# A mixture-of-experts block: last two experts scattered together in PSUM, and a reordered per-layer-embedding (PLE) gate

## The diff under test

Expert 31's gate-up output is turned before expert 30's down projection. The scatter results of experts 30 and 31 are accumulated in the same PSUM banks and added to `acc` once. To let the branch over extra blocks come before that, the last down projection stands in both branches. The PLE gate waits chunk by chunk (k) instead of by pairs and has another order. Its columns for the second token half are cut in pieces of 512, 256 and 256, the squares of the last piece are summed on VectorE, and one table load of the square root serves both halves.

```diff
+        fg_bc = ring[:, 10, 0:1024]
+        y_end = (ring[:, 21, 0:512], ring[:, 20, 1024:1536])
+        sel_end = [ring[:, 21, 1536 + i * T:1536 + (i + 1) * T] for i in range(2)]
         gate_s = ring[:, 8, :].rearrange("p (b n) -> p b n", b=TB)
         junk = ring[:, 9, :].rearrange("p (b n) -> p b n", b=TB)
 ...
@@ -393,8 +404,6 @@
             sp.wait_ge(dn_used, (E - 2) * 4)
             for u in range(4):
                 sp.dma_start(slot2(16 + u), two_chunks(w_ple_gate, u)).then_inc(s_ple_gate[u], 16)
-            sp.wait_ge(pproj_done, 4)
-            sp.dma_start(fg_bc, norm_final_g.partition_broadcast(P)).then_inc(s_fg, 16)
 ...
 
             for b in range(TB):
-                sp.wait_ge(fin_ready, 2 * b + 2)
+                sp.wait_ge(fin_ready[b], 2)
                 sp.dma_start(out[b * P:(b + 1) * P, :], gate_s[:, b, :]).then_inc(s_out, 16)
             sp.wait_ge(s_out, 32)
 
 ...
+            def evac_sel(n, scattered, b=4, to=sel):
                 act.wait_ge(selt_done, n + 1)
-                act.wait_ge(scat_done, 2 * n + 2)
-                act.activation(sel[:, :], bank(b)[:, 0:T], ACT.Copy).then_inc(sel_ready, 1)
-            def evac_y(n, b=7):
+                wait_pos(act, scat_done, 2 * scattered)
+                act.activation(to[:, 0:T], bank(b)[:, 0:T], ACT.Copy).then_inc(sel_ready, 1)
+            def evac_y(n, scattered, b=7, to=y_sb):
                 act.wait_ge(dn_used, n * 4 + 4)
-                wait_pos(act, scat_done, 2 * n + 2)
-                act.activation(y_sb[:, :], bank(b), ACT.Copy).then_inc(y_ready, 1)
+                wait_pos(act, scat_done, 2 * scattered)
+                act.activation(to[:, 0:BANK], bank(b), ACT.Copy).then_inc(y_ready, 1)
 
             def evac_gathered(n):
 ...
             evac_gu(E - 1)
-            evac_sel(E - 2)
-            evac_y(E - 2)
+            act.wait_ge(pproj_done, 4)
+            evac_sel(E - 2, 0, 4, sel_end[0])
+            evac_sel(E - 1, 0, 5, sel_end[1])
             sigmoid_glu(E - 1)
+            evac_y(E - 2, 0, 7, y_end[0])
+            evac_y(E - 1, 0, 0, y_end[1])
 ...
+            def sum_squares(b):
+                act.wait_ge(x2_ready, 2 * b + 2)
+                act.wait_ge(sq_ready, 4 + b)
+                squares(b, slice(0, D), 8 + b)
             gate_hi(0, 0)
             gate_hi(0, 1)
             x2_hi(0, 0)
 ...
-            gate_hi(1, 0)
-            gate_hi(1, 1)
+            for u in (1, 2):
+                for j in range(2):
+                    gate_hi(u, j)
+            sum_squares(0)
             x2_hi(1, 0)
             x2_hi(1, 1)
-            for u in (2, 3):
-                for j in range(2):
-                    gate_hi(u, j)
-            for b in range(TB):
-                act.wait_ge(x2_ready, 2 * b + 2)
-                act.wait_ge(sq_ready, 4 + b)
-                squares(b, slice(0, D), 8 + b)
+            gate_hi(3, 0)
+            gate_hi(3, 1)
+            sum_squares(1)
             for b in range(TB):
                 act.wait_ge(sq_ready, 5 + b)
 ...
                 root(b, 8 + b, 0)
+            act.activation(stat(62), stat(0), ACT.Sigmoid)
+            def sigmoid(piece):
+                b, cols = PIECES[piece]
+                act.wait_ge(rstd_ready, 3 + b)
+                act.wait_ge(gate_done, piece + 1)
+                act.activation(gate_s[:, b, cols], gate_bank(piece), ACT.Sigmoid,
+                               scale=stat(12 + b)).then_inc(gate_out, 1)
+            def square(piece):
+                b, cols = PIECES[piece]
+                act.wait_ge(x3_ready, piece + 1)
+                act.activation(junk[:, b, cols], acc[:, b, cols], ACT.Square, accum_out=stat(64 + piece)).then_inc(fin_sq, 1)
+            sigmoid(0)
+            sigmoid(1)
+            square(0)
+            square(1)
+            sigmoid(2)
+            square(2)
+            sigmoid(3)
+            square(3)
+            sigmoid(4)
+            act.activation(stat(60), stat(0), ACT.Sqrt)
             for b in range(TB):
-                act.wait_ge(rstd_ready, 3 + b)
-                for n in range(2):
-                    act.wait_ge(gate_done, 2 * b + n + 1)
-                    act.activation(gate_s[:, b, n * BANK:(n + 1) * BANK], bank(2 * b + n), ACT.Sigmoid,
-                                   scale=stat(12 + b)).then_inc(gate_out, 1)
-                act.activation(stat(60 + b), stat(0), ACT.Sqrt)
-                for n in range(2):
-                    act.wait_ge(x3_ready, 2 * b + n + 1)
-                    act.activation(junk[:, b, n * BANK:(n + 1) * BANK], acc[:, b, n * BANK:(n + 1) * BANK], ACT.Square,
-                                   accum_out=stat(16 + 2 * b + n)).then_inc(fin_sq, 1)
                 act.wait_ge(fin_sum, b + 1)
                 act.activation(stat(72 + b), stat(74 + b), ACT.Sqrt, bias=stat(0), scale=1.0 / D).then_inc(fin_sqrt, 1)
-                if b == 0:
-                    act.activation(stat(62), stat(0), ACT.Sigmoid)
+            for b in range(TB):
                 act.wait_ge(fin_rstd, b + 1)
+                act.wait_ge(fin_scaled, 2 * b + 2 if b == 0 else 5)
                 act.activation(gate_s[:, b, BANK:D], gate_s[:, b, BANK:D], ACT.Copy,
-                               scale=stat(76 + b)).then_inc(fin_ready, 1)
+                               scale=stat(76 + b)).then_inc(fin_ready[b], 1)
 
 ...
                 pe_step(e, e % 2, 16 * (e // 2 + GU_ROW), proj=e == PROJ_STEP)
             gate_up(E - 1, 1, 8 * E + 16 * (GU_ROW - 1))
             turn_sel(E - 2, E - 1)
-            down(E - 2, E - 1, 16, 0, s_dn_late)
             turn_gu(E - 1)
-            scatter(E - 2, E - 1, E)
-            pe.wait_ge(gut_read, E)
-            turn_sel(E - 1, 0, 3)
-            pe.wait_ge(hid_ready, E)
-            down(E - 1, 0, 16, 4, s_dn_last, 2)
+            turn_sel(E - 1, 0, 5)
+            down(E - 2, 0, 16, 0, s_dn_late)
 
             pe.wait_ge(lists_ready, 1)
             n_extra = pe.value_load(lists[0:1, 2 * N_EXTRA:2 * N_EXTRA + 1], min_val=0, max_val=N_EXTRA)
             with pe.If(n_extra > 0):
+                down(E - 1, 0, 16, 4, s_dn_last, 0)
+                pe.wait_ge(sel_ready, E)
+                pe.wait_ge(y_ready, E)
                 with pe.Fori(0, n_extra) as i:
                     n = i + E
 ...
+                    gather(n, 1, n - 1)
+                    turn_sel(n, n - 1)
                     turn_gathered(n)
 ...
+                    down(n, n - 1, i * 16 + 16, 4, s_dn_extra)
+                    scatter(n, n - 1, n + 1)
+                    pe.wait_ge(added, 2 * n)
+            with pe.If(n_extra < 1):
+                down(E - 1, 0, 16, 4, s_dn_last, 0)
             pe.wait_ge(sel_ready, E)
-            pe.wait_ge(added, 2 * E)
-            for b in range(TB):
+            pe.wait_ge(y_ready, E - 1)
+            pe.wait_ge(added, 2 * (E - 1))
+            def last_scatter(i, b):
                 for half in range(2):
                     s = slice(SLOTS * half, SLOTS * (half + 1))
-                    mm(bank(4 + 2 * b + half), sel[s, b * P:(b + 1) * P], y_sb[s, :], True, True).then_inc(last_scat, 1)
+                    last = mm(bank(4 + 2 * b + half), sel_end[i][s, b * P:(b + 1) * P], y_end[i][s, :], i == 0, i == 1)
+                    if i:
+                        last.then_inc(last_scat, 1)
+            last_scatter(0, 0)
+            pe.wait_ge(y_ready, E)
+            last_scatter(1, 0)
+            last_scatter(0, 1)
+            last_scatter(1, 1)
             def turn_x2(b):
                 for half in range(2):
                     pe.wait_ge(x2_ready, 2 * b + half + 1)
                     turn_x(b, range(4 * half, 4 * half + 4))
 
-            def gate(b, n, u):
-                pe.wait_ge(wpg_lo_ready, 2 * u + 2)
-                pe.wait_ge(hp_lo_ready, 2 * b + u // 2 + 1)
-                for j in range(2):
-                    last = three(bank(2 * b + n), wpg_hi[u][:, j, n * BANK:(n + 1) * BANK],
-                                 wpg_lo[u][:, j, n * BANK:(n + 1) * BANK], hp_hi[:, b, 2 * u + j, :],
-                                 hp_lo[:, b, 2 * u + j, :], u == 0 and j == 0, u == 3 and j == 1, True)
-                if u == 3:
+            def gate(piece, *ks):
+                b, cols = PIECES[piece]
+                for k in ks:
+                    pe.wait_ge(wpg_lo_ready, k + 1)
+                    pe.wait_ge(hp_lo_ready, 2 * b + k // 4 + 1)
+                    for i, (w, x) in enumerate(((wpg_hi, hp_hi), (wpg_hi, hp_lo), (wpg_lo, hp_hi))):
+                        last = mm(gate_bank(piece), x[:, b, k, :], w[k // 2][:, k % 2, cols],
+                                  k == 0 and i == 0, k == KD - 1 and i == 2)
+                if ks[-1] == KD - 1:
                     last.then_inc(gate_done, 1)
             turn_x2(0)
-            for u in range(2):
-                for n in range(2):
-                    gate(0, n, u)
+            for k in range(4):
+                gate(0, k)
```

(125 more changed lines are left out.)

## What the kernel has to compute

```python
for e in 32 experts:                       # rows xb routed to e
    gu = xb @ w_gate_up[e] + b_gate_up[e]  # 1024 x 2048
    glu, lin = min(gu[:, 0::2], 7), clip(gu[:, 1::2], -7, 7)
    hid = (lin + 1) * glu * sigmoid(1.702 * glu)
    x += scatter((hid @ w_down[e] + b_down[e]) * gate)   # 1024 x 1024
hp = rms_norm(x, norm_ple_g)
x = x + sigmoid(hp @ w_ple_gate) * (p @ w_ple_proj)      # 1024 x 1024
out = rms_norm(x, norm_final_g)
```

## The kernel as it stood

| what | value |
|---|---|
| median of 3 runs | 1127.36 us (1126.59 to 1128.06) |
| profiled execution | 1127.54 us, its span 1125.3 us |
| TensorE busy (matmuls) | 1052.2 us, 94% |
| VectorE, ScalarE busy | 367.0 us, 214.2 us |
| DMA in the middle of the span | 427 to 429 GB/s, engines 90% busy or more |
| DMA in the last two of 40 slices | 255 and 37 GB/s |
| chain that ended last | TensorE 48%, DMA 46%, VectorE 3%, ScalarE 1% |

### Its profile

The page is one execution under the profiler, slowest core; times in us unless marked ns, Lnnn a source line. Parts: engine busy times, 40 slices in busy tenths (PEclk is TensorE's granted clock), DMA queues, the critical chain, the costliest instruction groups (busy, mean ns, idle before and its releaser), DMA issues.

```text
span 1125.3 us, 13399 instructions
## 1 busy us (share of the span) xinstructions
PE 1052.2 (94%) x5392; PEld 477.4 (42%) x5392; DVE 367.0 (33%) x620; ACT 214.2 (19%) x324; POOL 21.7 (2%) x34
## 2 busy tenths in 40 slices
PE   7999999999999999999999999999999999999885
PEld 6998973333333333333333333333333333233244
DVE  5548756332222222232222222222222222122255
ACT  5346523111111111111111111111111111111027
POOL 1230000000000000000000000000000000000000
PEclk9999999999999999999999999999999999999998
DMA  8674799999999999999999999999999999999960
GB/s 322 234 301 182 291 373 412 428 427 428 429 429 428 429 429 429 429 429 429 429 427 427 429 428 429 427 429 429 428 428 429 429 429 429 427 428 427 424 255 37
DMA packets 37994, 441.08 MB, mean 392 GB/s; under 512 B 4432, under 2 KB 6352, under 8 KB 8272
## 3 DMA queue, kind: packets, MB, share of 16 engines
q1 hardware_dynamic: 37392, 438.99, 92.8%
q10 hardware_dynamic: 576, 1.72, 0.4%
HBM read 438.08 MB, written 2.62 MB: 392 GB/s over the span
## 4 chain that ended last, share of the span: by engine, by line
PE 48%; DMA 46%; DVE 3%; ACT 1%; issue 1%; SPq 0%; DVEq 0%; ACTq 0%
PE ps L693 46%; DMA ring<-in_w_down 44%; PE ps L950 1%; DMA ring<-in_w_o_pool 1%; PE ps L907 1%; DVE ring_split L1091 1%; DMA ring<-in_x_t 1%; ACT ring_split L475 1%; PE ps L914 0%; DVE sel L1085 0%; PE ps L788 0%; DVE acc L1433 0%; DVE ring L1432 0%; PE ps L829 0%; DVE ring L1104 0%
## 5 line engine op out<-in xcount | busy, mean ns | idle before, releaser
L693 PE MATMUL ps<-ring,xg 128*64 128x512 f32 x2048 | 450.9, 595 | 18.5 <-DMA ring<-in_w_gate_up 18.5
L693 PEld LDWEIGHTS ps<-ring,xg 128*64 128x64 f32 x2048 | 142.4, 137 | 323.1 <-issue 285.1
L693 PE MATMUL ps<-ring,mid 128*64 128x512 f32 x1024 | 231.2, 597 | 28.7 <-DMA ring<-in_w_down 27.1
L1292 DVE TENSOR_TENSOR xg<-ps,consts 128x512 f32<-128x512 f32 x32 | 22.1, 692 | 638.2 <-PE ps L907 638.2
L693 PEld LDWEIGHTS ps<-ring,mid 128*64 128x64 f32 x1024 | 69.7, 136 | 168.1 <-issue 120.7
L582 ACT ACTIVATE gu_sb<-ps 128x1024 f32<-128x1024 f32 x32 | 32.7, 1023 | 465.4 <-PE ps L693 465.4
L1321 DVE TENSOR_TENSOR acc<-acc,ps 128x1024 f32<-128x1024 f32 x64 | 75.0, 1214 | 0.0
L693 PE MATMUL ps<-acc_split,ring_split 128*128 128x256 f32 x384 | 70.3, 284 | 1.8 <-DVE ring L1104 1.8
L592 ACT ACTIVATE y_sb<-ps 128x512 f32<-128x512 f32 x32 | 19.1, 597 | 239.8 <-PE ps L693 239.8
L693 PE MATMUL ps<-y_sb,sel 64*128 64x512 f32 x256 | 63.6, 615 | 0.7 <-ACT y_sb L592 0.7
L693 PEld LDWEIGHTS ps<-acc_split,ring_split 128*128 128x128 f32 x384 | 60.2, 192 | 2.3 <-DVE ring L1104 2.2
(11 more groups left out here) (168 smaller groups left out, 626.1 us busy)
## 6 DMA issues: line engine op xcount, KB each, us to landing
ring<-in_w_gate_up SPq DMA_DIRECT2D x120, 2048.0 KB, 29.3
ring<-in_w_down SPq DMA_DIRECT2D x60, 2048.0 KB, 24.9
ring<-in_w_gate_up SPq DMA_DIRECT2D x16, 1024.0 KB, 10.2
ring<-in_w_in SPq DMA_DIRECT2D x15, 1024.0 KB, 5.3
ring<-in_w_down SPq DMA_DIRECT2D x8, 1024.0 KB, 30.2
ring<-in_w_out SPq DMA_DIRECT2D x4, 1024.0 KB, 4.8
ring<-in_w_ple_gate SPq DMA_DIRECT2D x4, 1024.0 KB, 33.9
ring<-in_w_o_pool SPq DMA_DIRECT2D x2, 1024.0 KB, 7.4
```

What stands on the lines that cost most here:

```text
L693: return pe.matmul(o, l, r, start=start, stop=stop, **kw)
L1292: tt(xg[:, h, :, :].rearrange("p (a c) s -> p a c s", a=2), bank(6).rearrange("p (c a s) -> p a c s", c=4, a=2), consts[:, C_FFN:C_FFN + K ...
```

## Timing with the edit

New time over old: 0.9959, so close to no change.

The changed kernel takes 1123.56 us (median of 9 runs, 1120.30 to 1124.33) against 1127.48 us (9 runs, 1126.59 to 1128.52): ratio 0.9959, 95% interval 0.9950 to 0.9967 (the two medians alone give 0.9965). It is 3.9 us faster; 8.8 us were forecast, and the time lies 0.8 us above the range. Three of the nine executions lie inside it (1120.30, 1120.99 and 1122.45 us).

A forecast was written before the change was run, and what follows sets the result against it. Transfers bound the kernel until the weights are in, then a serial end of about 40 us, where all the change acts. 4.4 + 1.8 + 2.6 = 8.8 us gain, so 1118.6 us, range 1115.3 to 1122.8.

The forecast's parts named there:

- that branch as only skipped: Branch over extra blocks: no extra block runs in this execution, so it is only skipped; no term in the sum.
- Start of the last down projection: Expert 31's down projection starts at about 1071.4 us instead of 1075.32, as its gate-up output is turned earlier.
- Start of the gate: After the last down projection: gate starts on its first chunk at about 1084.2 instead of 1088.68 us, gain 4.4.
- The gate: The gate's 96 matmuls: 256-column pieces cost half, the gap near 1097 closes; worth 1 to 2 us, 1.8 in the sum.
- the low clock at the start of the gate: First stretch of the gate, at clock 0.54: this slow start stays, no gain counted.
- The end: Behind the last matmul: last scaling about 4.1 us after TensorE instead of 7.3, outputs together cost 0.3 to 0.6; gain 2.6.
- two table loads behind the last matmul: In the 10.4 us end: two table loads and two 512-column pieces, to become one table load and one 256-column piece.
- a stall on fetched instructions: Branch now ahead of the last down projection: with low-clock waits, over 9 us lost, about 1130 us; chance of slower 0.02.

## Afterwards

### Why the prediction was wrong

**The main cause of the shortfall is a stall of TensorE at a taken branch, 2.92 us ahead of the last down projection, while a block of instructions is fetched, and the low clock that follows it.** The forecast counted that branch as only skipped, at 0 us. The change put the branch over the loop for extra blocks between the last two down projections. The product of the last swiglu was ready at 1073.11 us and the first matmul came at 1076.03; the projection took 8.74 us at a mean clock of 0.81, where it takes 7.3 us at 1.00. Together 2.92 + 1.42 = 4.3 us, of 5.0 us that the forecast missed by. With the branch left out of TensorE's program the kernel took 1117.73 us, and with it kept but the projection run ahead of it 1118.19, against 1123.56 for the change as it stands.

**Whether it stalls is decided by where branch and target lie in the instruction stream.** Waits that had long been fulfilled were put in ahead of the branch, to move it. Moved by 15 or 256 instructions the same code kept its gap (2.74 and 2.83 us; 1121.86 and 1121.84 us); moved by 128 it lost it (0.06 us; 1119.08 us). Between the kernels moved by 128 and by 256 the traces differ by 2.77 us of gap and 1.18 us of slower matmuls, 3.95 us, the medians by 2.8 us. In the changed kernel's gap the trace has one 16 KB packet (256 instructions) on the queue of TensorE's instructions, from 1073.19 to 1074.21 us; in the kernel moved by 128 no packet runs on it in the 8 us ahead of that projection. The first matmul came 1.8 us behind the packet's end, and what those are spent on stays open.

The Trainium skill, page "Runtime: NRT & Kernel Launch", section "Instruction fetch mechanics", says that instructions come in blocks of 256, and that a taken branch whose target is outside the present two blocks has to wait for a fetch. By that rule, the runs agree for jumps forward: target two blocks on, stall; next block, none. For jumps back they do not show it: TensorE's loop over the experts repeats 526 instructions, more than two blocks, and between 252.9 and 958.8 us the queue of its instructions moved no packet. The same section of the Trainium skill gives TensorE a buffer of 2048 instructions, within which a jump of 335 would fall; here such jumps stalled at three positions, so as a bound for a jump forward the measurement decides against it.

**Start of the last down projection: right but for this stall.** The prediction had expert 31's gate-up turned early, only the product left behind expert 30's projection, and so the start 10.8 us (1071.4 less 1060.6) behind the row in which ScalarE begins to evacuate expert 31's gate-up output; without the stall (the projection ahead of the branch) it was 10.63, with it 13.49. Transfers did not bound it: without the stall the projection ran its 7.32 us without a break.

**Start of the gate: the same.** Forecast 23.6 us behind that row (1084.2 less 1060.6), by letting the first chunk start as soon as its own parts are there; the step from the projection's end to the gate took 5.73 us (5.5 forecast, 6.27 before). Measured 23.67 without the stall, 27.96 with it, against 28.07 before. The whole gain of this step, 4.4 us forecast, was thus lost: 0.1 us was left.

**The gate: the size nearly right, one part of the reason missed.** 1.8 us were forecast and 2.4 measured (25.85 to 23.48 us), with and without the stall. The gap of 1.07 us in the middle of the gate, in which the second token half waited for its low parts, closed as forecast: in the changed kernel TensorE is not idle between the gate's first matmul and its last. Matmuls of 256 columns follow each other every 0.12 us, those of 512 every 0.23, half as forecast. The forecast let the low clock at the start of the gate stay, and it went: the first 6 us ran at 1.00 behind 1.07 us of waiting, in all nine traces with the changed tail, where the kernel before had 0.54 for 3.3 us behind 2.43 us of waiting. That the change removed it is not shown. Another execution with the same tail order as before (a copy never entered was added) ran that stretch at 1.00 behind the same 2.43 us, and was only 0.19 us shorter from the gate's first matmul to its last: it then waited 1.11 us for low parts of the gate's weights from VectorE.

**The end: the size right, one part of the reason wrong.** 2.6 us were forecast, and 10.77 became 7.92 us, 2.85 less. The forecast named two table loads behind the last matmul and took one away. But each kernel has one that starts there, and it runs beside other work; the one that went had begun 0.9 us ahead of the last matmul's end, and held up the last sigmoids. The parts are: from the last matmul to VectorE's first operation on the last piece 1.79 to 0.89 us; from there to the last scaling, with a piece of 256 columns, 5.17 to 1.99; the scaling 0.72 to 1.33, as ScalarE's two now follow each other; from its end to the end of the span 3.09 to 3.71, the two outputs together, for which 0.3 to 0.6 us had been allowed. The forecast counted the end from 1114.9 us, where the last matmul had ended at 1114.53; that shifts 0.4 us from the gate to the end and leaves the sum as it is.

**The step that failed is the branch, put at nothing in the sum.** The forecast said that it is only skipped. It named a stall on fetched instructions as the way to the other side, but gave it no term, and the range ended 0.8 us too low. In the kernel before the gap behind the branch was 0.69 us and ended with ScalarE's copy; that showed only that this branch at that place was free. Measured were 2.92 us of gap and 1.42 us of slower matmuls. Without them the forecast 1118.6 us would have been met within 0.9 us: the five kernels with the changed tail in which the branch did not stall TensorE, or was left out, took 1117.73 to 1119.08 us.

Left open are two things. The weight stream ahead of the tail came earlier or later from one execution to the next, by up to 2.5 us, and 1.93 us later in the profiled execution of the change; no run isolates a part of the changed code for it. And two of the nine executions of the change took only 1120.30 and 1120.99 us, at a mean clock of 0.998 over the whole execution, where the other seven have 0.995 to 0.997. With the register load moved ahead there is the same split: 1119.90 and 1120.27 us at 0.998, 1122.07 and 1122.78 at 0.996. The changed tail without the stall has 0.997 to 0.999. So the low clock behind the stall may be missing in some executions; there is no trace of these.

### What to carry to other kernels

A branch taken over rarely used code can cost 3 us or nothing, and which of the two can change with any edit ahead of it; look for an engine that idles with the releaser "issue" right behind a branch, look for a packet of its instruction queue in that gap, and work out from the compiled program in which blocks of 256 instructions branch and target lie. Keep work that is always done ahead of such a branch, out of its two arms: here that alone gives 5.4 us more than the change as it stands (1118.19 against 1123.56 us, where the kernel before took 1127.94 and 1127.48 us beside them). In every trace that has it, this stall is paid twice on TensorE, once as the gap and once as matmuls at the lower clock level behind it.

### What the runs showed of the hardware that was not expected

- A jump of 335 instructions forward on TensorE stalled by 2.7 to 2.9 us behind the ready operand (3.6 to 3.8 us of idle time in all) at three positions; jumps of 335 or 336 were free at three others, and jumps of 270 or 271 in three kernels. With each stall one packet of 16 KB ran on the queue of TensorE's instructions. In the changed kernel it took 1.02 us while the queues of the weights were full (418 GB/s in 1072.3 to 1076.0), and a later one, with next to no other traffic, 0.96 us.
- A loop that jumps back over 526 instructions brought no packet on that queue from 252.9 to 958.8 us.
- The register load from SBUF into TensorE made 1.05 us of that idle time (3.76 against 2.71 us with the load moved ahead), and the packet began as much earlier: 0.15 us ahead of the end of expert 30's down projection and not 0.92 us behind it.
- After 2.7 to 3.8 us of idle time the 32 matmul instructions took 8.5 to 9.9 us at mean clocks of 0.83 to 0.71; after 0.9 us they took 7.3 at 1.00. After 2.43 us, ahead of the gate in the kernel before, the clock was 0.54 in one execution and 1.00 in another.
